# Two mixers with the indexer scored one dense chunk earlier and eight of sixteen search rounds ahead of the attention, and a third mixer with its row zeroing issued from another queue

**Profiler page.** One profiled execution on the slowest core, in us unless ns is written; L12 is line 12 of the kernel. 1 busy time (PEld: TensorE's weight loads), 2 busy tenths in 40 slices (PEclk: granted clock), 3 DMA queues, 4 the chain that ended last, 5 costly groups with the idle time before them and its releaser, 6 DMA issues. The chain is left out here.

```text
span 2155.2 us, 30251 instructions
## 1 busy us (share of the span) xinstructions
PE 1975.8 (92%) x11384; PEld 1718.4 (80%) x11384; DVE 1204.0 (56%) x2338; ACT 850.7 (39%) x1402; POOL 524.3 (24%) x447
## 2 busy tenths in 40 slices
PE   6998898999999999889899999998998989799994
PEld 6898787888888889878788888878986878677773
DVE  3557875444543454787544453379922243488885
ACT  4354454222211344455421221133234452277772
POOL 2665421000000256533100000025543444200001
PEclk9999898999999999999999999999999999799997
DMA  4112322313221111232232322125657732689995
GB/s 163 60 60 68 85 84 115 126 63 117 102 73 59 53 68 43 79 94 67 108 131 83 117 82 93 59 100 108 108 138 233 206 127 108 230 326 410 409 410 199
DMA packets 73534, 288.80 MB, mean 134 GB/s; under 512 B 18241, under 2 KB 23105, under 8 KB 48961
## 3 DMA queue, kind: packets, MB, share of 16 engines
q1 hardware_dynamic: 64768, 255.67, 35.1%
q10 hardware_dynamic: 6048, 22.02, 2.6%
q0 software_dynamic: 2592, 9.44, 1.2%
HBM read 244.14 MB, written 37.19 MB: 131 GB/s over the span
## 5 line engine op out<-in xcount | busy, mean ns | idle before, releaser
L1295 PE MATMUL fill_ps<-w_hi,h_hi 128*128 128x256 f32 (+1 forms) x704 | 210.2, 299 | 7.9 <-PEq L3161 5.1
L1295 PE MATMUL fill_ps<-w_hi,h_lo 128*128 128x256 f32 (+1 forms) x704 | 205.3, 292 | 0.0
L1295 PE MATMUL fill_ps<-w_lo,h_hi 128*128 128x256 f32 (+1 forms) x704 | 205.0, 291 | 0.0
L322 POOL TENSOR_SCALAR norm_ss<-norm_ss 128x1 f32<-128x1 f32 x24 | 4.8, 201 | 796.3 <-ACT ffn_raw_d L316 739.0
L845 POOL TENSOR_TENSOR w_lo<-w_raw,w_hi 128x512 fp32r<-128x512 f32 x120 | 162.2, 1376 | 143.3 <-ACT w_hi L913 143.1
L516 DVE TENSOR_TENSOR ffn_silu<-ffn_silu,ffn_up 128x512 f32<-128x512 f32 x44 | 30.2, 687 | 286.6 <-ACT ffn_silu L474 286.6
L1792 POOL TENSOR_TENSOR w_lo<-w_raw,w_hi 128x512 fp32r<-128x512 f32 x96 | 144.7, 1535 | 137.6 <-ACT w_hi L1876 137.6
L474 ACT ACTIVATE ffn_silu<-ffn_up 128x512 f32<-128x512 f32 x44 | 26.3, 598 | 337.1 <-PE ffn_up L575 337.1
L528 DVE TENSOR_TENSOR x<-ffn_down,x 128x512 f32<-128x512 f32 x176 | 119.1, 689 | 71.2 <-PE ffn_down L590 70.4
L575 PE MATMUL ffn_up<-h_hi,w_hi 128*128 128x512 f32 x384 | 152.1, 396 | 3.5 <-PEq L792 3.5
L1295 PEld LDWEIGHTS fill_ps<-w_hi,h_hi 128*128 128x128 f32 x704 | 142.0, 202 | 13.1 <-issue 10.6
(11 more groups left out here) (454 smaller groups left out, 5352.3 us busy)
## 6 DMA issues: line engine op xcount, KB each, us to landing
moe_raw_gu<-in_w_e_gu SPq DMA_DIRECT2D x46, 1024.0 KB, 11.2
w_raw<-in_w_mix SPq DMA_DIRECT2D x28, 1024.0 KB, 5.0
w_raw<-in_w_two SPq DMA_DIRECT2D x23, 1024.0 KB, 5.2
moe_raw_d<-in_w_e_down SPq DMA_DIRECT2D x23, 1024.0 KB, 7.9
w_raw<-in_w_gate SPq DMA_DIRECT2D x22, 1024.0 KB, 5.6
w_raw<-in_w_up SPq DMA_DIRECT2D x22, 1024.0 KB, 6.7
ffn_raw_d<-in_w_down SPq DMA_DIRECT2D x22, 1024.0 KB, 4.9
moe_in<-in_zero SPq DMA_DIRECT2D x23, 512.0 KB, 8.0
```

What stands on the lines that cost most here:

```text
L322: self.core.nc.gpsimd.tensor_scalar(s_t, s_t, 1.0 / D, NORM_EPS, ALU.mult, ALU.add).then_inc(self.rooted, 1)
L1295: last = nc.tensor.matmul(b[:, 0:cols], aw[:, k, t * P:(t + 1) * P], ww[:, k, 0:cols], start=k == 0 and n == 0, stop=k == KD - 1 and n == 2)
```

**Old kernel.**

| what | value |
|---|---|
| median of 3 runs | 2157.55 us |
| the profiled execution's own time | 2156.96 us |
| its span in the trace | 2155.2 us |
| TensorE (PE) busy | 1975.8 us, 92% |
| VectorE (DVE) busy | 1204.0 us, 56% |
| ScalarE (ACT) busy | 850.7 us, 39% |
| GpSimd (POOL) busy | 524.3 us, 24% |

**Task.**

```python
def dsa_attention(q, k, v, q_idx, k_idx, w_idx, topk):      # topk = min(256, 512 // 4) = 128
    ...
        s_idx = jnp.einsum('bhqd,bkd->bhqk', qib, k_idx).astype(jnp.float32) * idx_scale
        score = jnp.einsum('bqh,bhqk->bqk', wib, jax.nn.relu(s_idx))
        mask, qpos = causal_mask(start, S)
        score = jnp.where(mask[None], score, -jnp.inf)
        _, sel = lax.top_k(score, topk)
        ...
for l in range(2):                                           # first block, twice
    h = rms_norm(x, attn_norm[l])
    proj = h @ w_in[l]                                       # split into q, k, v of the three attentions, indexer, gates
    ...
    x = x + jnp.concatenate([o_fox, o_diff, o_dsa], axis=-1) @ w_out[l]
    h = rms_norm(x, ffn_norm[l])
    gate, up = jnp.split(h @ w_gate_up[l], 2, axis=-1)
    x = x + (jax.nn.silu(gate) * up) @ w_down[l]
```

**Modification.** In the first two mixers the indexer's transposes stand ahead of the third tile of chunk 2 instead of ahead of chunk 3, and its scores between the tiles of chunks 2 and 3. Eight search rounds instead of three stand ahead of the attention, and the other half rounds sit at other steps. The second group's normalisation comes after the weighing, and the third group's after the seventh search round instead of after the first. Filling chunk 8 is packed over fewer steps, and units 12 and 13 are turned one step later. In the third mixer the zeroing of rows is issued by ScalarE, one of 23 per step from step 9 on, instead of by the sync queue, three behind each head's stacks; the first head's stacks wait for the sums within chunks instead of for the first half of the outputs.

```diff
...
 UNITS = 2 * FOX + 4 + 4
-TOP_EARLY = 3
+TOP_EARLY = 8
...
 for _n, _x in enumerate((c, t, part) for c in range(5, MIX_IN) for t in range(TB) for part in range(len(PARTS))):
-    DENSE.setdefault(_n // 3 if _n < 36 else 12 + (_n - 36) * 11 // 12, []).append(_x)
-UNIT_AT = {4: 4, 5: 5, 8: 6, 9: 7, 12: 8, 13: 9, 16: 10, 17: 11, 18: 12, 20: 13, 26: 14, 28: 15, 44: 16, 45: 17, 51: 18, 56: 19}
+    DENSE.setdefault(_n // 3 if _n < 36 else 12 + (_n - 36) * 3 // 4 if _n < 48 else 22 + (_n - 48) * 11 // 12 if _n < 60 else _n - 27, []).append(_x)
+UNIT_AT = {4: 4, 5: 5, 8: 6, 9: 7, 12: 8, 13: 9, 16: 10, 17: 11, 19: 12, 21: 13, 26: 14, 28: 15, 44: 16, 45: 17, 51: 18, 56: 19}
 LOAD_AT = {8: 2, 9: 6, 10: 14, 11: 24, 12: 32, 13: 46, 14: 62}
-SPLIT_AT = {6: 0, 7: 4, 8: 8, 9: 19, 10: 25, 11: 36, 12: 45, 13: 60, 14: 72, MIX_CHUNKS: 83}
+SPLIT_AT = {6: 0, 7: 4, 8: 8, 9: 18, 10: 25, 11: 36, 12: 45, 13: 60, 14: 72, MIX_CHUNKS: 83}
 SQUARE_AT = {0: 3, 8: 4, 12: 5, 34: 6, 44: 7}
-SEARCH_AT = {_n: _j for _j, _n in enumerate(_m for _m in range(44) if _m % TB < 2 or _m in (22, 26, 30, 34))}
+SEARCH_AT = {_n: _j for _j, _n in enumerate((0, 1, 5, 8, 17, 20, 21, 24, 25, 28, 29, 32, 33, 36, 40, 41))}
 LAST = STEPS + 4
...
-        order = [("dense", n) for n in range(3 * TB)] + [("idx", n) for n in range(3)]
-        order += [("dense", n) for n in range(3 * TB, 5 * TB - 1)] + [("unit", 0), ("unit", 1), ("dense", 5 * TB - 1), ("unit", 2), ("unit", 3)]
+        order = [("dense", n) for n in range(3 * TB - 2)] + [("idx", n) for n in range(3)]
+        order += [("dense", n) for n in range(3 * TB - 2, 5 * TB - 1)] + [("unit", 0), ("unit", 1), ("dense", 5 * TB - 1), ("unit", 2), ("unit", 3)]
         for n in range(LAST + 1):
...
                     for t in range(TB):
+                        if c == 2 and t == 2:
+                            for m, dst in enumerate((iq_t[0], iq_t[1], ik_t)):
+                                act.wait_ge(idx_turned, m + 1)
+                                nc.scalar.copy(dst, bank("idx", m)[:]).then_inc(idx_out, 1)
                         evict(c, t)
+                        if c == 2 and t >= 2:
+                            relu_of(t - 1)
                         if c == 0 and t == 0:
...
                         nc.scalar.activation(e[:], e[:], ACT.Ln, bias=1.0).then_inc(logged, 1)
-                for m, dst in enumerate((iq_t[0], iq_t[1], ik_t)):
-                    act.wait_ge(idx_turned, m + 1)
-                    nc.scalar.copy(dst, bank("idx", m)[:]).then_inc(idx_out, 1)
                 for t in range(TB):
                     evict(3, t)
-                    if t < TB - 1:
-                        relu_of(t + 1)
+                    if t == 0:
+                        relu_of(TB - 1)
                 square(2)
...
                 normalise(0, 0)
+                weigh(1)
+                weigh(2)
                 sum_squares(1)
-                normalise(1, 0)
-
                 dve.wait_ge(ones, 3)
...
                 nc.vector.tensor_scalar(fqk[:, :, FOX:2 * FOX, HEAD + 1:HEAD + 2], c_of, -HEAD ** 0.5, None, ALU.mult).then_inc(c_done, 1)
-                for i in BLK:
-                    weigh(i)
+                weigh(TB - 1)
+                normalise(1, 0)
                 dve.wait_ge(weighed, 3 * IDX)
...
                 dve.wait_ge(masked, 3)
-                sum_squares(2)
                 for r in range(TOP_EARLY):
...
                     take(r)
-                    if r == 0:
+                    if r == TOP_EARLY - 3:
+                        sum_squares(2)
+                    if r == TOP_EARLY - 2:
                         normalise(2, 0)
...
                         (take if SEARCH_AT[n] % 2 else find)(TOP_EARLY + SEARCH_AT[n] // 2)
-                    if n == TB * (TOPK // 8 - TOP_EARLY):
+                    if n == 52:
                         dve.wait_ge(taken, 3 * (TOPK // 8))
...
                     for t in range(TB):
+                        if c == 2 and t == 2:
+                            pe.wait_ge(idx_ready, 1)
+                            for m in range(3):
+                                turn_idx(m)
                         for part in range(len(PARTS)):
                             dense(c, t, part)
+                        if c == 2 and t >= 2:
+                            if t == 2:
+                                pe.wait_ge(idx_out, 3)
+                            score_idx(t - 1)
                 pe.wait_ge(lf_done, 1)
...
                 last.then_inc(c_sum, 1)
-                pe.wait_ge(idx_ready, 1)
-                for m in range(3):
-                    turn_idx(m)
                 for t in range(TB):
...
                         dense(3, t, part)
-                    if t < TB - 1:
-                        if t == 0:
-                            pe.wait_ge(idx_out, 3)
-                        score_idx(t + 1)
+                    if t == 0:
+                        score_idx(TB - 1)
                 for t in range(TB):
...
 Z_AT, GELU_AT, Z_SPLIT_AT = 8, 13, 21
+ZERO_AT = 9
 OUT2 = [(c, t) for c in range(2) for t in range(TB)] + [(c, t) for t in range(TB) for c in range(2, 4)]
...
         stacked = [sem("stacked0"), sem("stacked1")]
+        within_summed = sem("within_summed")
         norm = RouteNorm(core, "m2", [gate1a[:, n * D:(n + 1) * D] for n in range(2)], rel_bias[:, 0:D], banks[2:6],
...
                     sp.dma_start(core.u_save[f * P:(f + 1) * P, :], u_t[:, f, :]).then_inc(u_saved, 16)
-
-                def zero_rows(first, last):
-                    for b in range(first, min(last, BLOCKS)):
-                        sp.dma_start(core.moe_in[b * P:(b + 1) * P, :], w["zero"].partition_broadcast(P)).then_inc(emptied, 16)
...
                     if j == 0:
-                        sp.wait_ge(y_summed, 1)
+                        sp.wait_ge(within_summed, 1)
                     if j >= 2:
...
                         load(c)
-                    zero_rows(3 * j, 3 * j + 3)
                 sp.wait_ge(emptied, 16 * BLOCKS)
...
                         evict_unit(REL_UNIT_AT[n])
+                    if 0 <= n - ZERO_AT < BLOCKS:
+                        b = n - ZERO_AT
+                        act.dma_start(core.moe_in[b * P:(b + 1) * P, :], w["zero"].partition_broadcast(P)).then_inc(emptied, 16)
                     if n in REL_GATE and REL_GATE[n][1] == 1:
...
                     for g in range(GROUPS):
-                        nc.tensor.matmul(y_of(g), within[:, g, :], u_c[:, g, :], start=g // 2 % 8 == 0, stop=False)
+                        last = nc.tensor.matmul(y_of(g), within[:, g, :], u_c[:, g, :], start=g // 2 % 8 == 0, stop=False)
+                    last.then_inc(within_summed, 1)
...
```

**Forecast.** TensorE was taken to bound the first two mixers. Each loses 14 us and regains about 9, net 5 slower; the third saves 4: 2157.55 + 10 - 4, about 2163 us, range 2146 to 2177.

**After the run.** The edit cost 0.83% of the run time.

The changed kernel takes 2173.66 us, the median of 6 runs (2166.84 to 2186.99), against 2158.0 us before in 6 runs (2153.79 to 2159.57). The ratio is 1.0083, with a 95% interval of 1.0053 to 1.0113: about 0.8% slower. Two losses and a gain stand behind it. (A mixer so measured ends behind its attention: the first one at 349.1 us of the span before.)

What follows compares the result with a forecast made beforehand.

Steps and rivals of the forecast that it cites:

- TensorE would stand still for about 12 us: Ahead of the attention, each of the first two mixers: unit 1's transpose waits about 12 us for the third group's normalisation.
- About 2 us more of matmuls at the lower clock: After that wait, in each of the first two mixers: about 2 us more, making 14 us lost per mixer.
- About 9 us back: Attention steps of the first two mixers: five fewer search rounds return about 9 of TensorE's 18 us idle time, per mixer.
- The search held up the attention round for round: Rival, first two mixers: 20 us of rounds and clock return per mixer, about 2142 us; faster by over 0.2%: chance 0.27.
- About 4 us: Third mixer: stacks asked for about 2 us sooner and a second head's not behind zero rows save about 4 us.

**Why the prediction was right, and where its sizes were off.**

The prediction was 2163 us, slower, in a range of 2146 to 2177 us; the time is 2173.66 us, against 2158.0 us before. The main cause is the one that it named: in each of the first two mixers TensorE stands still for 15.1 us ahead of the attention, since the transpose of the first unit of keys needs the third group's normalisation, and the change puts seven search rounds of 3.2 us ahead of that on VectorE instead of one. With the normalisation put back behind the second round alone, the kernel took 2158.3 us instead of 2173.7; TensorE then waited 5.8 us (second mixer 4.4) for the first softmax, whose row maximum stood behind the eight rounds. With only three rounds ahead of the attention as well, that wait was 0.4 us in the first mixer and the time 2147.7 us, below the kernel before because the third mixer's gain stayed.

- **"TensorE would stand still for about 12 us": right, somewhat small.** The normalisation ended at 110.09 us where the prediction had 108, since the weighing ahead of it ended at 82.3 us and not near 80, and TensorE was ready 1.5 us sooner than before (94.42 against 95.90 us), so the wait was 15.1 us.
- **"About 2 us more of matmuls at the lower clock": right.** The transpose that had waited and the dense tile behind it took 5.6 us at a granted clock of 0.54, against 3.6 us at 1.00 before. The stretch in the changed kernel (stretch and its length, PE, PEld, DVE, ACT and POOL busy us, granted clock, DMA share, GB/s):

```profile
110.20:115.80 5.60, 5.60 (x29) 5.49 (x30) 2.96 (x10) 0.69 (x1) 5.52 (x6) 0.54 0.21 38
```

  and in the kernel before:

```profile
96.70:100.30 3.60, 3.60 (x29) 3.34 (x30) 3.52 (x12) 1.21 (x2) 3.52 (x5) 1.00 0.00 0
```

  From 110.2 to 115.2 us alone the granted clock was 0.50, the lower of the engine's two levels (1.2 of 2.4 GHz), and it followed on 15.1 us without a matmul. The Trainium skill, "TensorE: Matmul & The Clock Gate", Part 1, says that the half clock is the state after idling and that activity releases it; the trace agrees, with matmuls of the tile 0.21 us apart until 115.3 us and 0.12 us apart from 115.4 us on.
- **"About 9 us back" per mixer from five rounds fewer in the attention steps: wrong, and the step that failed.** Nothing came back: over the 200 us from the first score on, VectorE's busy time fell from 139.2 to 124.8 us and TensorE did the same work in the same time; from first to last score the attention took 223.3 us before and 223.0 us after, 222.5 and 223.2 us in the second mixer. TensorE's idle time there, 18 of 200 us before, was read as if VectorE's load set it. Most of it is set elsewhere: in the changed kernel's first mixer 2.9 us are a wait for units that GpSimd splits, 3.1 us one for a stack's DMA, and 4.2 us stand ahead of a value product, with no cause in the profile. With all thirteen rounds left out of the steps of the kernel before, these three were 3.6, 1.8 and 4.2 us, and the time was 2157.0 against 2156.7 us. So the loss per mixer was not 14 - 9 = 5 us but 14.1 and 16.2 us.
- **"The search held up the attention round for round", the way to the other side: refuted by the kernel without the thirteen rounds**, in which VectorE had 37 us less to do in 200 us of a mixer, and the ratio of the times was 0.9989 (0.9977 to 1.0001).
- **"About 4 us" saved in the third mixer: right in sign, a third of the size.** The stretch became 13.3 us shorter; with the third mixer's part alone the kernel took 2144.8 us, about 12 us less than before. The prediction priced the sooner start of the first stacks (the DMA copies that lay a head's units out), which by itself gave 3 us, and that a second head's stacks no longer stood behind zero rows. It did not price how far the zero rows held the sync queue and its copies up: the third head's stacks were asked for 10.6 us later among them, and the median landing of a 128 KB copy of the last such stacks was 9.4 us, and 5.5 us with the rows moved. The wait of 11.6 us that it put down to the first stacks was two waits: 3.4 us for the first head, and 8.2 us later for the third head, whose stacks stood behind zero rows. The Trainium skill, "DMA: Bandwidth & Descriptors", section "Queues, rings and completion order", has the queues of SyncE and ScalarE as rings on the same 16 engines; no row here tells the engines apart, but the trace shows the bytes change queue only, 12.06 MB less on the one (255.67 to 243.61 MB) and as many more on the other (22.02 to 34.08 MB). For the third head's stacks another time helped too: with the rows moved, the first of them starts at 1623.8 us, behind those stacks. For the last ones it did not, since 17 zero rows from ScalarE fell into their 70 us where 12 from SyncE had. Whether the other queue helped there, or that the rows came one by one instead of three in a row, wasn't tried.

The two wrong sizes had opposite signs: 14.1 + 16.2 - 13.3 = 17.0 us, where the prediction had 5 + 5 - 4 = 6. So the direction was earned by the wait that was foreseen, but it was luck that the time stayed within the range: with only the 4 us that were counted on from the third mixer, the changed kernel would have taken about 2183 us (2173.66 + 9.3, an estimate), above the 2177 us where the range ends.

**What to carry to other kernels.**

Before work is moved off an engine to relieve a stage, ask which wait of the bounding engine that engine ends, and count only those: VectorE was busy for 139 of 200 us here, and taking 37 us of it away made nothing faster. Work pulled ahead on an in-order engine delays all that stands behind it there, so what another engine needs next (here a normalisation of 2.3 us) must go first. And bulk transfers that nothing reads soon, such as zero fills, should not be put ahead of small urgent transfers in the same queue: moved to another queue and one per step, they left the small copies their time.

**What the runs showed of the hardware beyond what was expected.**

Bulk transfers of 512 KB on the same queue, twelve in 70 us and three at a time, stretched the landing of 128 KB copies within the on-chip memory to a median of 9.4 us, at 209 GB/s over that stretch. With seventeen of them one by one from ScalarE's queue, at 251 GB/s, the same copies took 5.5 us. So the bytes moved do not account for it, and both rates are far from the 409 GB/s that the kernel reaches elsewhere. ScalarE took on 23 DMA issues of 0.5 us each between attention steps of the third mixer with no cost that shows: with that part of the change alone TensorE's waits for ScalarE's probabilities there were 2.4 and 0.6 us, against 2.5 and 0.6 us before.
